# Two root-mean-square norms applied to products of the scaled stream, and the embeddings turned earlier

## The chip, the cores and the metric

The kernel runs on one core of one Trainium2 chip. The metric is the device time of one execution in microseconds (us); before the change it is 2161.09 us, the median of three runs (2159.89 to 2164.5).

## What is computed

Two transformer layers on 512 tokens of width 1024, and then a third layer with latent attention and a gated linear recurrence, all in float32. Only the end of the last layer matters here:

```python
x = x + jnp.concatenate([a, r], axis=-1) @ w_o[l]
h = rms_norm(x, g_ffn[l])
x = x + (jax.nn.silu(h @ w_gate[l]) * (h @ w_up[l])) @ w_down[l]
gate = jax.nn.sigmoid(rms_norm(x, g_ple[l]) @ w_ple_gate[l])
x = x + gate * (p[l].astype(x.dtype) @ w_ple_proj[l])
```

`rms_norm(x, g)` is `x * rsqrt(mean(x*x) + 1e-6) * g`, the mean over the 1024 columns of one token; `p` are the embeddings, 256 columns for each token. The factor of a token is the same for all its columns, so it can be applied to the outputs of a product as well as to its inputs.

## The kernel before

**The stream and the products.** The stream x is held transposed: eight tiles X[0..7], each 128 columns of the model by 512 tokens. A product multiplies one chunk of weights (8 x 128 rows by 256 columns, 1 MB) with the eight operand tiles and fills two PSUM banks of 128x512. To keep float32 accuracy each factor is split in two fp32r parts, high and low, and each of the 8 steps k does three matmuls for each of the two banks: high x high, low weights x high, high weights x low. That is 48 matmuls a product (`product`, line 672; matmuls on lines 685, 688 and 691). The operands lie in `H_hi` and `H_lo`.

**The weights.** SP loads chunk after chunk in the order of a plan into three raw buffers (`load_w`, line 561, issued on line 569): chunk i + 3 when chunk i is cut. ScalarE cuts the high part (line 1283), VectorE the low part (line 1767), each into two buffers, so that the cut of chunk i waits until the product of chunk i - 2 is done. `take(i)` in an engine's program cuts chunks i and i + 1 if they aren't yet. Every engine runs its instructions in the order written; semaphores are waited on in that order.

**Names for the first four products of the last feed-forward layer (ffn2).** In the plan they are `ffn2_gate0[0]`, `ffn2_up0[0]`, `ffn2_gate0[1]`, `ffn2_up0[1]`; here **G1, U1, G2, U2**. They use banks 0 and 1, 2 and 3, 0 and 1, 2 and 3. Ahead of them stand the four products of `mix_o`, behind ffn2's 22 gates and ups stand downs; the last eight, `ffn2_down1`, take half as many rows, two for each pair of banks. Then come `ple_proj` (the embeddings' projection: 48 matmuls into eight banks one after the other) and four `ple_gate` products.

**A norm before the change (n = 1 ahead of ffn2, n = 2 ahead of ple_gate).** `residual` on VectorE adds each pair of banks into X (line 1973); ScalarE squares the new tile (line 1309); GpSimd adds up squares 0 to 5 (`rms_gather`, line 2497, instruction on 2486). TensorE sums the columns of this and of squares 6 and 7 (`stream_sums`, line 1222, instruction on 722). VectorE makes the variance (1808), ScalarE the root (1534), VectorE the reciprocal (2162) and four diagonals (1843), and TensorE spreads them over a bank B[4] (`rms_spread`, line 969, instruction on 729). Then `rms_operand` (VectorE, line 2165) multiplies X, gain and B[4] into one of three tiles (2171), ScalarE rounds it to `H_hi` (1298), and VectorE (2176, odd d) or GpSimd (2481, even d) takes the low part. The product behind it starts when the first of these operands is there.

**The embeddings.** SP issues their load (line 627) ahead of the load of U2's weights:

```python
if i == where["ffn2_gate0"][0]:
    for s in due(seen, ("rms_low", 1, DT - 1)):
        e.wait_ge(*s)
    e.dma_start(view(e_home, 0, TT, 2 * P), t["p_2"].rearrange("l a (i p) d -> p (l a i) d", p=P)).then_inc(
        *mark(p_landed, "p"))
load_w(i + 3)
```

At i = G1, i + 3 is U2. Behind `ffn2_down1` TensorE transposes them (line 1239) into B[6] and B[7], ScalarE moves and splits them (1735, 1298), GpSimd takes the low part, and `ple_proj` starts (lines 1251, 1252 and 1255).

**The end.** ScalarE takes the sigmoid of each gate bank (1292), VectorE multiplies by the projection (2450) and adds to X (2453), TensorE transposes back (1268), and four DMAs store the result.

**Where the changed form is already in use.** The layer norms of the first layers (`norm_products`, line 779) scale the stream on ScalarE into `H_hi` (1330), take its low part on VectorE (1872), run the first two products on it, and scale what the banks hold (1886, 1889) when they are moved out.

Of the kernel before, what the change touches and what calls it, by code (L numbers as in the profile page):

```python
# [132 lines left out]
def program(nc, t, out):  # L133
    with ExitStack() as ctx:
# [244 lines left out]
        inv_dev, mean_dev, ln_full = G[10], G[11], G[21:24]  # L379
        norm_sum, norm_rows = stat[:, 232:240], E[18][0:4, :]  # L380
# [275 lines left out]
        def tensor_program(e):  # L656
# [15 lines left out]
            def product(i, hi, lo, hi_of, lo_of, start=True, stop=True, order=None, before=(), tiles_of=None):  # L672
# [5 lines left out]
                for k in order:  # L678
                    for b in range(n // P):
# [12 lines left out]
                        if last and stop:  # L692
                            ins.then_inc(*mark(bank_full, "full", pos + b))
                        elif last and b == n // P - 1:
                            ins.then_inc(*mark(bank_full, "half", i))
                        elif tiles_of is not None and b == n // P - 1:
                            ins.then_inc(*mark(tile_used, "tile_used", tiles_of, k))
                if tiles_of is not None:
                    marks.table[("tile_used", tiles_of, DT - 1)] = marks.table[("full", pos + n // P - 1)]
                if stop:  # L700
                    marks.table[("used", i)] = marks.table[("full", pos + n // P - 1)]
                else:
# [102 lines left out]
            def ffn(name, n_ln, hi_of, lo_of, norm=None):  # L805
                for part in range(2):
                    for j, g, u in ffn_chunks(name, part)[0]:
                        if norm is not None and part == 0 and j == 0:
                            norm_products(norm)
# [4 lines left out]
                        product(u, H_hi, H_lo, hi_of, lo_of)  # L814
                    residual(f"{name}_down{part}", 2, G_hi, G_lo, lambda f: ("ghi", name, FFN_PARTS[part][0] + f),
# [153 lines left out]
            def rms_spread(n):  # L969
                for s in due(seen, ("diag", "rms", n), (("normed", 3, DT - 1), ("emptied", place_of[where["mix_o"][1]]), ("rms_full", 1, DT - 1))[n]):  # L970
                    e.wait_ge(*s)
# [250 lines left out]
            def stream_sums(n):  # L1222
                for i, (sq, ready) in enumerate(((x_squares, ("sq_added", "rms", n, 5)), (sq_ring[1], ("sq", "rms", n, 6)),
                                                 (sq_ring[0], ("sq", "rms", n, 7)))):
                    for s in due(seen, ready, ("rms_var", 1) if n == 2 else ("emptied", place_of[where["mix_o"][1]] + 1)):
                        e.wait_ge(*s)
                    ins = column_sums(sq, P, i == 0, i == 2, B[5])
                ins.then_inc(*mark(sums_full, "rms_sums", n))

            stream_sums(1)  # L1230
            rms_spread(1)
            ffn("ffn2", None, lambda k: ("h", "rms", 1, k), lambda k: ("rms_low", 1, k))


            for k in range(2):
                for i in range(TT):
                    for s in due(seen, ("p",), ("emptied", place_of[where["mix_o"][-1]] + 1)):
                        e.wait_ge(*s)
                    ins = e.transpose(B[6 + k][:, i * P:(i + 1) * P], view(e_home, 0, TT, 2 * P)[:, i, k * P:(k + 1) * P], ident)
                ins.then_inc(*mark(turned_full, "p_turned", k))  # L1240
            stream_sums(2)
            i = where["ple_proj"][0]
            take(i)
            for d in range(DT):
                if d == DT // 2:
                    rms_spread(2)
                pos, c = place_of[i] + d, slice(d * P, (d + 1) * P)
                for k in range(2):
                    for s in due(seen, ("hi", i), ("lo", i), ("ghi", "p", k), emptied(pos)):
                        e.wait_ge(*s)  # L1250
                    e.matmul(bank_at(pos)[:, :], w_tile(i, False)[:, k, c], G_hi[k], start=k == 0, stop=False)
                    e.matmul(bank_at(pos)[:, :], w_tile(i, True)[:, k, c], G_hi[k], start=False, stop=False)
# [1400 lines left out]
```

## Time and profile before

| | us |
|---|---|
| median of three runs | 2161.09 |
| profiled execution, its own time | 2161.66 |
| its span, first to last instruction | 2159.9 |
| TensorE busy (share of the span) | 2026.9 (94%) |
| VectorE busy | 1037.0 (48%) |
| ScalarE busy | 698.2 (32%) |
| GpSimd busy | 361.6 (17%) |
| mean granted clock of TensorE | 0.965 |

The page names engines PE (TensorE matmuls), PEld (its weight loads), DVE (VectorE), ACT (ScalarE), POOL (GpSimd) and SP. Rows of a timeline begin with the start and the duration in us, from the start of the span; a row that ends in brackets tells how long its engine was idle before it and what ended that. Matmuls are pipelined: one lasts 0.39 us in the records, and they start 0.227 us apart at the full clock. L685 is line 685 of the kernel; a line is often that of a helper. The granted clock is 1.00 at 2.4 GHz and 0.50 at 1.2 GHz.

### The profile page before, as it was taken

To read this page: it belongs to the slowest core of one execution; us is meant where nothing else is said; L and a number is where in the kernel's file an instruction comes from. 1 tells how busy PE (TensorE), PEld (TensorE's weight loads), DVE (VectorE), ACT (ScalarE), POOL (GpSimd) and SP (SyncE) were. 2 spreads that over 40 slices of the span, in tenths; PEclk is the share of its full clock that TensorE was granted. 3 is DMA by queue.
4 is the path that set the end of the run, shared out by engine and by line. 5 is a ranking of instruction groups with operands and counts; after the bars stand their busy time and mean duration, and the time that the engine had idled before them with its cause. 6 is when DMAs were issued, how large, how long until landed. Compare 5 with 4: busy or idle time off the path is not lost.

```text
span 2159.9 us, 24207 instructions
## 1 busy us (share of the span) xinstructions
PE 2026.9 (94%) x9913; PEld 1663.5 (77%) x9913; DVE 1037.0 (48%) x1388; ACT 698.2 (32%) x939; POOL 361.6 (17%) x283
## 2 busy tenths in 40 slices
PE   4999889999999999999999998998977899999988
PEld 3888768888877777688888887976766788888877
DVE  5657764554557454573232245446565422232243
ACT  2222322122233544342212232445532322222242
POOL 2302341001033210252100032001101201000120
PEclk8999989999999999999999996999978899999999
DMA  8554255565432221123233231421201132332230
GB/s 326 195 195 156 98 176 185 190 214 191 150 103 85 79 98 59 40 83 113 74 104 104 80 92 32 136 83 39 75 14 59 47 123 85 96 109 90 86 98 39
DMA packets 186096, 237.60 MB, mean 110 GB/s; under 512 B 8680, under 2 KB 167154, under 8 KB 185730
## 3 DMA queue, kind: packets, MB, share of 16 engines
q1 hardware_dynamic: 184240, 234.94, 32.9%
q8 instruction: 78, 1.28, 0.3%
q10 hardware_dynamic: 1746, 1.11, 0.2%
q14 instruction: 32, 0.26, 0.0%
HBM read 231.80 MB, written 4.24 MB: 109 GB/s over the span
## 4 chain that ended last, share of the span: by engine, by line
PE 49%; DVE 4%; issue 1%; ACT 1%; POOL 0%; DVEq 0%; POOLq 0%; ACTq 0%
PE bank L691 12%; PE bank L688 12%; PE bank L685 12%; PE bank L722 2%; PE bank L1180 1%; PE bank L1083 1%; PE bank L1112 1%; PE bank L1176 1%; PE bank L1116 1%; PE bank L1115 1%; PE bank L1103 0%; PE bank L729 0%; DVE w_lo L1767 0%; PE bank L1088 0%; DVE scratch L2374 0%
## 5 line engine op out<-in xcount | busy, mean ns | idle before, releaser
L1767 DVE TENSOR_TENSOR w_lo<-w_raw,w_hi 128x2048 fp32r<-128x2048 f32 (+2 forms) x170 | 367.7, 2163 | 514.6 <-ACT w_hi L1283 503.2
L685 PE MATMUL bank<-operand_hi,w_hi 128*128 128x512 f32 x1464 | 577.6, 395 | 14.1 <-issue 4.5
L691 PE MATMUL bank<-operand_lo,w_hi 128*128 128x512 f32 x1464 | 574.6, 393 | 1.0 <-DVE operand_lo L1837 0.6
L688 PE MATMUL bank<-operand_hi,w_lo 128*128 128x512 f32 x1464 | 574.7, 393 | 0.5 <-DVE w_lo L1767 0.5
L1283 ACT ACTIVATE w_hi<-w_raw 128x2048 fp32r<-128x2048 f32 (+2 forms) x170 | 297.4, 1749 | 290.8 <-PE bank L691 171.8
L685 PEld LDWEIGHTS bank<-operand_hi,w_hi 128*128 128x128 f32 x1464 | 278.1, 190 | 74.3 <-issue 11.0
L691 PEld LDWEIGHTS bank<-operand_lo,w_hi 128*128 128x128 f32 x1464 | 277.5, 190 | 61.3 <-POOL operand_lo L2481 1.8
L688 PEld LDWEIGHTS bank<-operand_hi,w_lo 128*128 128x128 f32 x1464 | 278.0, 190 | 58.3 <-DVE w_lo L1767 1.0
L688 PE MATMUL bank<-hidden_hi,w_lo 128*128 128x512 f32 x664 | 261.6, 394 | 12.2 <-DVE w_lo L1767 12.1
L685 PE MATMUL bank<-hidden_hi,w_hi 128*128 128x512 f32 x664 | 262.3, 395 | 0.5 <-ACT w_hi L1283 0.5
L691 PE MATMUL bank<-hidden_lo,w_hi 128*128 128x512 f32 x640 | 251.1, 392 | 0.0
L2481 POOL TENSOR_TENSOR hidden_lo<-scratch,hidden_hi 128x512 fp32r<-128x512 f32 x76 | 98.7, 1321 | 906.2 <-DVE scratch L1998 774.0
L688 PEld LDWEIGHTS bank<-hidden_hi,w_lo 128*128 128x128 f32 x664 | 125.9, 190 | 41.9 <-DVE w_lo L1767 15.2
L1298 ACT ACTIVATE hidden_hi<-scratch 128x512 fp32r<-128x512 f32 x76 | 48.0, 632 | 324.0 <-DVE scratch L1998 270.1
L1292 ACT ACTIVATE scratch<-bank 128x512 f32<-128x512 f32 x91 | 53.8, 597 | 290.7 <-PE bank L691 280.9
L685 PEld LDWEIGHTS bank<-hidden_hi,w_hi 128*128 128x128 f32 x664 | 125.9, 190 | 28.2 <-ACT w_hi L1283 1.4
L691 PEld LDWEIGHTS bank<-hidden_lo,w_hi 128*128 128x128 f32 x640 | 121.6, 190 | 25.3
L1791 DVE SCALAR_TENSOR_TENSOR mod_acc<-mod_raw,c_act,mod_acc 128x1024 f32<-128x1024 f32 x87 | 114.7, 1318 | 7.7 <-DMA mod_raw<-in_w_ada_dram 5.9
L1998 DVE TENSOR_TENSOR scratch<-bank,scratch 128x512 f32<-128x512 f32 x62 | 42.4, 692 | 143.6 <-PE bank L691 143.6
L1309 ACT ACTIVATE scratch<-stream 128x512 f32<-128x512 f32 x56 | 35.1, 628 | 129.9 <-DVE stream L1862 71.2
L2486 POOL TENSOR_TENSOR scratch<-scratch 128x512 f32<-128x512 f32 x36 | 62.1, 1724 | 55.5 <-ACT scratch L1309 55.2
L1975 DVE SCALAR_TENSOR_TENSOR stream<-bank,modulations,stream 128x512 f32<-128x512 f32 x48 | 35.0, 748 | 54.6 <-PE bank L691 53.9
(363 smaller groups left out, 2371.3 us busy)
## 6 DMA issues: line engine op xcount, KB each, us to landing
mod_raw<-in_w_ada_dram SPq DMA_DIRECT2D x42, 1024.0 KB, 5.8
w_raw<-in_ffn_w_gate_dram SPq DMA_DIRECT2D x22, 1024.0 KB, 5.4
w_raw<-in_ffn_w_up_dram SPq DMA_DIRECT2D x22, 1024.0 KB, 5.3
w_raw<-in_conv_w_in_dram SPq DMA_DIRECT2D x12, 1024.0 KB, 5.2
w_raw<-in_ffn_w_down_dram SPq DMA_DIRECT2D x16, 768.0 KB, 4.5
w_raw<-in_w_in_dram SPq DMA_DIRECT2D x12, 1024.0 KB, 5.4
w_raw<-in_w_gate_dram SPq DMA_DIRECT2D x11, 1024.0 KB, 5.3
w_raw<-in_w_up_dram SPq DMA_DIRECT2D x11, 1024.0 KB, 5.3
```

The costliest lines, as they stand in the source:

```text
L685: e.matmul(bank, wh[:, k, c], hi[k], start=first, stop=False)
L688: e.matmul(bank, wl[:, k, c], hi[k], start=False, stop=False)
L691: ins = e.matmul(bank, wh[:, k, c], lo[k], start=False, stop=stop and last)
L722: ins = e.matmul(bank[:, c0 + i:c0 + i + 1], ap[0:rows_, i * P:(i + 1) * P], cst[0:rows_, C_ONES:C_ONES + 1], start=first and i == 0 and c ...
L1283: e.activation(w_hi[i % 2][:, 0:n], w_raw[i % 3][:, 0:n], ACT.Copy).then_inc(*mark(hi_cut, "hi", i))
L1292: e.activation(dst, bank_at(pos)[:, :], func, scale=scale).then_inc(*mark(act_moved, *event))
L1298: e.activation(dst, src, ACT.Copy).then_inc(*mark(act_operand, *event))
L1767: e.tensor_tensor(w_lo[i % 2][:, 0:n], w_raw[i % 3][:, 0:n], w_hi[i % 2][:, 0:n].bitcast(F32), ALU.subtract).then_inc(*mark(lo_cut, "lo", i))
L1791: e.scalar_tensor_tensor(out=acc[:, :], in0=w, scalar=ck, in1=acc[:, :], op0=ALU.mult, op1=ALU.add).then_inc(*mark(dve_mods, "mod_used" if ...
L1998: e.tensor_tensor(prod_ring[count % 4], bank_at(pos)[:, :], gate_ring[count % 4], ALU.mult).then_inc(*mark(dve_bank, "prod", name, count))
L2481: e.tensor_tensor(dst, full, hi.bitcast(F32), ALU.subtract).then_inc(*mark(pool_operand, *event))
L2486: e.tensor_tensor(dst, a, b, ALU.add).then_inc(*mark(pool_stream, *event))
```

## The change

For both norms the operand of the first products is the stream times the gain alone, cut into high and low part while the stream's tiles become ready. The token's factor is moved from B[4] into a tile `inv_rms` and multiplied into the banks.

For n = 1 only G1 and U1 work that way. G1 runs seven steps, then TensorE sums the squares, runs the eighth, two steps of U1, the spread, and the rest of U1. Meanwhile the operands are made as before, each as soon as U1 has used the tile that it overwrites (`tile_used`), and G2 and all behind it use those. For n = 2 all four gate products work on the scaled stream, and no normalised operand is made. GpSimd now adds up all eight squares. The embeddings are transposed at the end of ffn2's second part, ahead of `ffn2_down1`. The last gate product fills one bank after the other (`by_bank`). SP's program is not changed.

TensorE:

```diff
+            def rms_products():
+                i, u = where["ffn2_gate0"][0], where["ffn2_up0"][0]
+                take(i)
+                product(i, *raw_of(1), stop=False, order=range(DT - 1))
+                stream_sums(1)
+                product(i, *raw_of(1), start=False, order=[DT - 1])
+                take(u)
+                product(u, *raw_of(1), stop=False, order=range(2), tiles_of="rms")
+                rms_spread(1)
+                product(u, *raw_of(1), start=False, order=range(2, DT), tiles_of="rms")
...
             def stream_sums(n):
...
+                for s in due(seen, ("sq_added", "rms", n, DT - 1), ("rms_var", 1) if n == 2 else ("emptied", place_of[where["mix_o"][1]] + 1)):
+                    e.wait_ge(*s)
+                column_sums(x_squares, P, True, True, B[5]).then_inc(*mark(sums_full, "rms_sums", n))
...
+                    if norm == "rms" and part == 1:
+                        turn_p()
...
+            stream_sums(2)
+            for j, i in enumerate(where["ple_gate"]):
                 take(i)
-                product(i, H_hi, H_lo, lambda k: ("h", "rms", 2, k), lambda k: ("rms_low", 2, k))
+                product(i, *raw_of(2), by_bank=j == DT // 2 - 1)
+                if j == 0:
+                    rms_spread(2)
```

ScalarE, in `residual` (the wait on mix_o's last product ahead of U1's cut, and the scaled copy behind each square), and then its main order:

```diff
-                    if n_ln is not None and n_ln < 3 and i == where[name][-1]:
+                    if (rms == 1 or n_ln is not None and n_ln < 3) and i == where[name][-1]:
                         cut(i + 2)
...
+                                e.activation(H_hi[d], X[d], ACT.Identity, scale=rms_gain[rms][:, d:d + 1]).then_inc(
+                                    *mark(act_operand, "raw", "rms", rms, d))
...
             residual("mix_o", 1, rms=1)
             rms_root(1, "rms_root")
+            cut(where["ffn2_up0"][0] + 1)
+            inv_move(1)
             rms_operand(1)
-            ffn("ffn2", rms=2)
...
+            cut(where["ffn2_up0"][0] + 2)
+            ffn("ffn2", rms=2, norm="rms")
```

`rms_operand(1)` on ScalarE has the two Silus of G1's banks behind its third tile. ScalarE's `ffn` splits the two transposed tiles ahead of `ffn2_down1`, VectorE's takes their low parts.

VectorE:

```diff
+            def rms_lows(n, name, first, last):
+                for d in range(first, last):
...
+                    e.scalar_tensor_tensor(out=H_lo[d], in0=X[d], scalar=rms_gain[n][:, d:d + 1], in1=H_hi[d].bitcast(F32), op0=ALU.mult,
+                                           op1=ALU.subtract).then_inc(*mark(dve_operand, "raw_lo", "rms", n, d))
...
                 for c, i in enumerate(where[name]):
                     take(i)
+                    if rms is not None and c and c % parts == 0:
+                        rms_lows(rms, name, 2 * (c // parts) - 2, 2 * (c // parts))
...
+                    if n and d == 2:
+                        for b in range(2):
+                            rms_out(place_of[where["ffn2_gate0"][0]] + b, gate_ring[b], n, ("gate_in", "ffn2", b))
...
+            cut(where["ffn2_up0"][0] + 1)
+            rms_operand(1, rms_gain[1], lambda d: ("x_added", "mix_o", d))
+            cut(where["ffn2_up0"][0] + 2)
+            for b in range(2):
+                rms_out(place_of[where["ffn2_up0"][0]] + b, prod_ring[b], 1, ("up_in", "ffn2", b))
...
+                e.tensor_tensor(prod_ring[b], prod_ring[b], gate_ring[b], ALU.mult).then_inc(*mark(dve_bank, "prod", "ffn2", b))
...
             for j, i in enumerate(where["ple_gate"]):
                 take(i)
+                for b in range(2):
+                    d = 2 * j + b
+                    rms_out(place_of[i] + b, gate_ring[d % 4], 2, ("ple_in", d), ("x_last", d - 4) if d >= 4 else None)
```

`rms_out` waits for the bank and for `inv_rms` and multiplies them; its event is also the one that frees the bank.

## Rows read from the trace of the kernel before

**Rows 1.** The page, part 1: busy time, share of the span, instructions.

```profile
PE 2026.9 (94%) x9913; PEld 1663.5 (77%) x9913; DVE 1037.0 (48%) x1388; ACT 698.2 (32%) x939; POOL 361.6 (17%) x283
```

**Rows 2.** Timeline of PE from mix_o's end to G2: start, duration, instruction.

```profile
1708.80 2.87 PE L722 MATMUL bank<-constants,scratch 128*128 128x1 f32 x24
1713.29 2.08 PE L729 MATMUL bank<-diagonals,constants 128*128 128x128 f32 x8 [1.61 <-DVE diagonals L1843]
1716.92 0.76 PE L685 MATMUL bank<-operand_hi,w_hi 128*128 128x512 f32 x1 [1.55 <-issue]
...
1741.87 0.39 PE L685 MATMUL bank<-operand_hi,w_hi 128*128 128x512 f32 x1
```

**Rows 3.** Stretches: length; PE, PEld, DVE, ACT, POOL busy; PEclk, DMA share, GB/s.

```profile
1686.00:1690.00 4.00, 4.00 (x13) 3.17 (x14) 1.43 (x3) 3.03 (x3) 2.59 (x2) 0.66 0.76 231
...
1716.90:1722.90 6.00, 5.80 (x13) 4.13 (x14) 5.88 (x9) 3.74 (x6) 3.94 (x3) 0.50 0.00 1
```

**Rows 4.** Timeline of PE from ffn2_down1's end to the gate products.

```profile
2079.16 1.03 PE L1239 MATMUL bank<-constants,scratch 128*128 128x128 f32 x8
...
2091.89 1.05 PE L729 MATMUL bank<-diagonals,constants 128*128 128x128 f32 x8
...
2102.43 0.77 PE L685 MATMUL bank<-operand_hi,w_hi 128*128 128x512 f32 x1 [4.04 <-ACT scratch L1292]
```

**Rows 5.** Timelines of ACT and DVE in the gate products.

```profile
2115.81 1.28 ACT L1292 ACTIVATE scratch<-bank 128x512 f32<-128x512 f32 x2 [8.96 <-PE bank L691]
2126.69 1.28 ACT L1292 ACTIVATE scratch<-bank 128x512 f32<-128x512 f32 x2 [7.80 <-PE bank L691]
...
2151.13 0.69 DVE L2453 TENSOR_TENSOR stream<-stream,scratch 128x512 f32<-128x512 f32 x1
```

**Rows 6.** Timeline of ACT in ffn1's layer norm: a scaled copy, a square.

```profile
905.41 0.71 ACT L1330 ACTIVATE operand_hi<-stream,columns 128x512 fp32r<-128x512 f32 x1
906.02 0.61 ACT L1309 ACTIVATE scratch<-stream 128x512 f32<-128x512 f32 x1
```

**Rows 7.** Timelines of ACT, DVE and PE ahead of mix_o's third product.

```profile
1681.39 1.90 ACT L1283 ACTIVATE w_hi<-w_raw 128x2048 fp32r<-128x2048 f32 x1
1683.39 2.29 DVE L1767 TENSOR_TENSOR w_lo<-w_raw,w_hi 128x2048 fp32r<-128x2048 f32 x1 [2.57 <-ACT w_hi L1283]
1685.74 0.80 PE L688 MATMUL bank<-hidden_hi,w_lo 128*128 128x512 f32 x1 [1.89 <-DVE w_lo L1767]
```

**Rows 8.** Timelines of POOL, DVE and PE in ffn2_down1, at an odd product.

```profile
2052.97 2.67 POOL L2486 TENSOR_TENSOR scratch<-scratch 128x512 f32<-128x512 f32 x2 [11.69 <-ACT scratch L1309]
2054.77 2.22 DVE L1767 TENSOR_TENSOR w_lo<-w_raw,w_hi 128x1280 fp32r<-128x1280 f32 x1 [1.93 <-ACT w_hi L1283]
...
2058.98 0.39 PE L688 MATMUL bank<-hidden_hi,w_lo 128*128 128x512 f32 x1
```

**Rows 9.** Line 1872, low parts of scaled stream: duration ns min/median/max, first and last start.

```profile
L1872 DVE SCALAR_TENSOR_TENSOR operand_lo<-stream,columns,operand_hi x24: 750/1728/1783, 210.0 to 932.6; 128x512 fp32r<-128x512 f32 x24
```

**Rows 10.** Timeline of DVE, first and last operand of the norm ahead of ffn2.

```profile
1715.41 2.06 DVE L2171 SCALAR_TENSOR_TENSOR scratch<-stream,vectors,bank 128x512 f32<-128x512 f32 x3 [2.17 <-PE bank L729]
...
1724.24 0.69 DVE L2176 TENSOR_TENSOR operand_lo<-scratch,operand_hi 128x512 fp32r<-128x512 f32 x1 [0.70 <-ACT operand_hi L1298]
```

**Rows 11.** Timeline of SP: the issue of U2's load.

```profile
1725.42 0.46 SPq L569 DMA_DIRECT2D w_raw<-in_w_up_dram  x1
```

**Rows 12.** DMA issues (count, size, median us to landing): all, 1724 to 1728, 1656 to 1668.

```profile
w_raw<-in_w_up_dram SPq DMA_DIRECT2D x11, 1024.0 KB, 5.3
...
w_raw<-in_w_up_dram SPq DMA_DIRECT2D x1, 1024.0 KB, 7.1
...
w_raw<-in_w_gate_dram SPq DMA_DIRECT2D x1, 1024.0 KB, 11.2
```

**Rows 13.** Timeline of ACT at the second norm's root.

```profile
2085.28 1.28 ACT L1534 ACT_TABLE_LOAD   x1
2086.58 0.21 ACT L1534 ACTIVATE stats<-stats 128x4 f32<-128x4 f32 x1
```

More of the change, by code:

```diff
@@ L670, in take, with product @@
                     mod_sum(g // 4 - 1)
-            def product(i, hi, lo, hi_of, lo_of, start=True, stop=True, order=None, before=(), tiles_of=None):
+            def product(i, hi, lo, hi_of, lo_of, start=True, stop=True, order=None, before=(), tiles_of=None, by_bank=False):
                 _, kt, n, _ = plan[i]
@@ L677, in product @@
                 order = list(order or range(kt))
-                for k in order:
-                    for b in range(n // P):
+                both = range(n // P)
+                for ks, bs in [(order, (b,)) for b in both] if by_bank else [((k,), both) for k in order]:
+                    for k, b in [(k, b) for k in ks for b in bs]:
                         bank, c = bank_at(pos + b)[:, :], slice(b * P, (b + 1) * P)
@@ L1222, in stream_sums @@
             def stream_sums(n):
[L1223 to L1240, printed above, removed]
@@ new lines, in turn_p @@
+            def turn_p():
+                for k in range(2):
+                    for i in range(TT):
+                        for s in due(seen, ("p",), ("emptied", place_of[where["mix_o"][-1]] + 1)):
+                            e.wait_ge(*s)
+                        ins = e.transpose(B[6 + k][:, i * P:(i + 1) * P], view(e_home, 0, TT, 2 * P)[:, i, k * P:(k + 1) * P], ident)
+                    ins.then_inc(*mark(turned_full, "p_turned", k))
+            ffn("ffn2", None, lambda k: ("h", "rms", 1, k), lambda k: ("rms_low", 1, k), "rms")
@@ L1366, in ffn @@
                                   hidden_free(name, part, f))
+                    if norm == "rms" and part == 1:
+                        for k in range(2):
+                            split(p_hi[k], B[6 + k][:, :], ("ghi", "p", k), ("p_turned", k), ("used", where["ffn2_down0"][-1]))
                     residual(f"{name}_down{part}", 2, n_ln if part == 1 else None, rms if part == 1 else None)
@@ L1980, in residual @@
                                 ln_gather(n_ln, d)
+                if rms is not None:
+                    rms_lows(rms, name, DT - 2, DT)
+                if rms == 1:
+                    cut(where[name][-1] + 2)
                 if n_ln is not None and n_ln < 3:
@@ L2003, in ffn @@
                     down = f"{name}_down{part}"
+                    if norm == "rms" and part:
+                        for k in range(2):
+                            for s in due(seen, ("ghi", "p", k), ("used", where["ffn2_down0"][-1])):
+                                e.wait_ge(*s)
+                            e.tensor_tensor(p_lo[k], B[6 + k][:, :], p_hi[k].bitcast(F32), ALU.subtract).then_inc(*mark(dve_operand, "glo", "p", k))
                     residual(down, 2, gate, gate_event, n_ln if part else None,
-                             (lambda d: ("x_added", f"{name}_down0", d)) if part else x_ready)
+                             (lambda d: ("x_added", f"{name}_down0", d)) if part else x_ready, 2 if norm == "rms" and part else None)
             for b in rowbuf:
@@ L2497, in rms_gather @@
             def rms_gather(n):
-                for i in range(1, SUMMED):
+                for i in range(1, DT):
                     add(x_squares, x_squares, sq_ring[(i - 1) % 2], ("sq_added", "rms", n, i),
```

96 lines of the change are left out of this document (55 added, 41 removed).

## The prediction

> **What bounds the kernel now.** I read the page first: TensorE is busy 94% of the span [rows 1]. So a change pays where TensorE stands still or runs slowly, and costs where it makes TensorE wait. Both norms that the change touches are such places. The timeline of TensorE shows the first: after mix_o's last product come 24 column-sum instructions at 1708.80, 1.61 us of idling for the diagonals, a spread of 2.08 us, 1.55 us of idling for the first operand, and only then G1 [rows 2]. The table of stretches shows what follows such a gap: for six microseconds the granted clock is 0.50, the lower level of 1.2 GHz [rows 3]. The second place has the embeddings' transposes and the sums behind ffn2_down1, and 4.04 us of idling ahead of the gate products [rows 4].
>
> The measure for all that follows is one product at full pace: two like evacuations of undisturbed gate products lie 2126.69 - 2115.81 = 10.88 us apart, 0.227 us for each of 48 matmuls [rows 5].
>
> **First norm, what goes.** From 1708.80 (mix_o done) to 1741.87 (G2 starts) TensorE takes 33.1 us for G1 and U1 [rows 2]; at full pace two products are 21.8. After the change G1 starts at once on the scaled stream. The sums shrink from 24 to 8 instructions (2.87/3, 0.9 at most) and stand ahead of G1's last step; the spread stands inside U1 and costs 1.0, as where TensorE is warm [rows 4]. Is everything there in time? ScalarE waits until about 1710 for mix_o's end, cuts U1 (1.90), then has square, copy, square, copy, whose starts lie 0.6 us apart [rows 6, 7]: done by 1714.4; GpSimd's last two adds, 1.3 each [rows 8], by 1716. G1, from 1710 on, is in its first seven steps until 1719.5, so the sums don't wait. The diagonals come 1.6 us after the sums [rows 2]; G1's last step and two of U1 cover 4.1. VectorE's two low parts (0.75 us at the least, 1.78 at the most [rows 9]) and U1's low cut end by 1718.5, before U1 starts at 1721.8. So 33.1 becomes 21.8 + 0.9 + 1.0 = 23.7: **-9.4 us**.
>
> **First norm, what comes.** (a) On ScalarE two scaled copies now stand ahead of the cut for mix_o's third product, 0.6 us each, and TensorE already waits for that cut and its low part, 1.89 us [rows 7]. Nothing covers it: **+1.2**. As the idling grows to 3.1 us, the clock may also stay low longer. Behind this wait the clock is 0.66 over 4 us, some 2.7 us of half clock; behind the gap at G1 it is 6 us [rows 3]. Bounds 0 and (6 - 2.7)/2 = 1.6; I take **+0.8**, the middle, as 3.1 us is the idling of neither row. Later copies meet cuts with 3 us of room.
>
> (b) The load of U2's weights. SP's program is unchanged: ahead of this load it waits for the last low part of this norm, issues the embeddings' load, and then this one. Before, that low part ended at 1724.93 [rows 10], and U2 ran only at 1752.75 (1741.87 + 10.88). Now the normalised operands come late, since the spread stands behind G1, and TensorE comes early. Let S be the end of the spread. TensorE is through with U1's last six steps and G2 at S + 8.2 + 10.9 = S + 19.1. Against it:
> - ScalarE moves the spread, 0.6 as an evacuation takes [rows 5], and a hand-over: S + 0.7.
> - Eight operands are made; before, 1715.41 to 1724.93, 9.5 us [rows 10]. Now two evacuations of G1 on VectorE lie between, 0.65 each: S + 11.5.
> - SP issues U2's load 0.5 later, and it landed 7.1 us after its issue, behind the embeddings; the median of such loads is 5.3 [rows 11, 12]: S + 19.1.
> - The high cut takes 1.90 and the low cut 2.29 [rows 7]. On VectorE U1's evacuation, which frees U2's bank, stands behind that cut, 0.7: S + 24.1 with the hand-overs.
>
> So TensorE idles 5.0 us, where before there was none. The nearest row is the 4.04 us ahead of the gate products: there the first bank was evacuated 13.4 us after the start (2102.43 to 2115.81), where 10.5 is full pace, 2.9 lost to the clock [rows 4, 5]. Together **+8.0**, most of what this norm gains. Bounds: 0, if the load lands 5 us sooner, and 13, if the transfers behind it, now free to be issued straight after it, share its bandwidth.
>
> One duration in that chain has a second price. VectorE's low part of the fourth operand waits for ScalarE, which first loads a table for G1's two Silus. A load is 1.28 us, and the square root behind one started 0.02 us after its end [rows 13]; the sum goes by that. The Trainium skill, ScalarE: Activation LUTs, section What ACT_TABLE_LOAD costs, adds a drain of 1.38 us to every switch of tables. The trace disagrees with that drain; by it, as an estimate, U2's load would be issued 1.4 us later and the kernel take 1.4 us more.
>
> **Second norm.** Before, from 2079.16 (down1 done) to 2151.82, the last sum into the stream, is 72.7 us [rows 4, 5]. After: projection 10.9, sums 0.9, four gate products 43.5, spread 1.0, drain 0.2, and at the end VectorE's five instructions instead of four (0.69 each [rows 5], 3.4): 59.9. **-12.8.** Checks: the projection comes back to its first bank at 2079.2 + 10.9/2 = 2084.6. By then ScalarE has two squares and two copies (2.4), the cut of the first gate weights (1.9) and this bank's evacuation (0.6) behind it, 4.9 us after down1's end: 2084.1, so 0.5 us to spare. Root, diagonals and the second cut lie under the first gate product. By-bank order brings forward bank 6 alone; bank 7 sets the end.
>
> The transposes are not gone: their 1.0 us [rows 4] moves to the end of ffn2's last up, **+1.0**. The two splits that they bring hold up ScalarE by 1.2 us, ahead of the cut for down1's second product; this starts only 30 matmuls, 6.8 us, after the transposes, and high and low cut need about four. In ffn2_down1 the copies push the odd cuts by 1.2: their low part ended at 2056.99 beside GpSimd's adds, now 2058.2, and TensorE wants it at 2058.98 [rows 8]. Covered by 0.8 us: 0. If that cover goes, see the last rival.
>
> **Sum.** -9.4 + 1.2 + 0.8 + 8.0 - 12.8 + 1.0 = -11.2. The profiled execution took 2161.66 us (span 2159.9 and 1.8 around it), 0.57 above the median of 2161.09. 2161.66 - 11.2 = 2150.5; as a median **2149.9**. About 0.2%, 4.3 us, is what a measurement here can tell from no change.
>
> **Rivals.**
> - *The load is in time* (20%): the operand chain or the landing is 5 us quicker, U2 waits for nothing and the clock holds: 2149.9 - 8.0 = 2141.9. For it: the median of 5.3 us. Against: every step of the chain has a row. A stall of 1 or 2 us without a fall of the clock lies between.
> - *The load is later still* (16%): the next two weight loads now follow within 1 us. A load behind the stream's reload took 11.2 us [rows 12], so queueing counts. Up to 5 us more: 2154.9.
> - *Nothing is won* (5%): TensorE stops ahead of the sums or the spread for as long as now, because squares, adds and low parts come later than I have them; about 2160.
> - *Slower* (4%): in ffn2_down1, at the three odd cuts behind copies, the low part comes too late. It decides once it comes more than 0.8 us later than I have it. Each stall costs its overrun, and 2.9 more if the clock falls: at 2.5 us over, 3 x 5.4 = 16.2, hence 2166.1. For it: low parts of this form took 1.73 in the median and 0.75 at the least [rows 9]. Against: the new low parts stand behind this cut in VectorE's order, and the adds should end as it starts. The Trainium skill, SBUF — State Buffer, section Who interferes with whom, has a VectorE instruction with two SBUF inputs and a GpSimd one that reads SBUF block each other for a whole instruction; the rows of both lengths agree with a block of about one us.
>
> **Chances and range.** The forecast has 55%, and 2147 to 2153 on its own. The range must hold 8 in 10: down to 2141.5 it takes in the load in time, up to 2155 the later one. Faster by over 0.2% (below 2156.8) are the first three cases, 0.55 + 0.20 + 0.16 = 0.91; same is 0.05, slower 0.04.
>
> **What would show it.** Right: no gap on TensorE from mix_o's last product through U1; the embeddings' load issued some 12 us after the spread; then one gap of about 5 us at U2, put down to U2's cut or to the evacuation behind it, with a clock of 0.50 after it; no gap from down1 to the last gate product. Wrong: no gap at U2 (the load is in time), gaps inside ffn2_down1 (the copies delay the cuts), or one ahead of the sums.

## The result, and the profile after

| kernel | median us (lowest to highest, runs) |
|---|---|
| before | 2161.09 (2158.56 to 2164.50, 5) |
| changed | 2150.84 (2147.53 to 2154.21, 5) |

The ratio, estimated from all the executions and not from the two medians, is 0.995, with a 95% interval of 0.9933 to 0.9967: the changed kernel is faster, by 10.3 us in the medians, against a forecast of 2149.9. The profiled execution of the changed kernel took 2148.44 us (span 2146.6). One line of its page, part 1, answers to [rows 1]; TensorE's share is the same, its busy time 6.4 us less and its instructions 32 fewer, the sums that fell away:

```profile
PE 2020.5 (94%) x9881; PEld 1659.2 (77%) x9881; DVE 1048.9 (49%) x1406; ACT 702.9 (33%) x947; POOL 360.7 (17%) x281
```

The line numbers have moved: products are now at L690 to L696 (685 to 691 before), sums L727, spread L734, evacuations to VectorE with the scaling L2223, sums into the stream L2526, the embeddings' transposes L1256, the output's L1287.

**TensorE.** The timeline of PE of the changed kernel: start, duration, instruction, and in brackets the idling ahead of it and who ended it.

```profile
1684.19 0.50 PE L690 MATMUL bank<-hidden_hi,w_hi 128*128 128x512 f32 x1 [1.60 <-ACT w_hi L1302]
1686.58 0.50 PE L693 MATMUL bank<-hidden_hi,w_lo 128*128 128x512 f32 x1 [1.90 <-DVE w_lo L1803]
...
1709.89 0.39 PE L690 MATMUL bank<-operand_hi,w_hi 128*128 128x512 f32 x1
...
1719.41 0.94 PE L727 MATMUL bank<-constants,scratch 128*128 128x1 f32 x8
...
1724.44 1.05 PE L734 MATMUL bank<-diagonals,constants 128*128 128x128 f32 x8
...
1733.51 0.39 PE L690 MATMUL bank<-operand_hi,w_hi 128*128 128x512 f32 x1
...
1749.27 0.76 PE L690 MATMUL bank<-operand_hi,w_hi 128*128 128x512 f32 x1 [4.71 <-DVE scratch L2223]
...
2022.73 1.03 PE L1256 MATMUL bank<-constants,scratch 128*128 128x128 f32 x8
...
2137.88 4.59 PE L1287 MATMUL bank<-constants,stream 128*128 128x128 f32 x25 [1.00 <-DVE stream L2526]
```

Two lines of the kernel before belong beside it, the first wait at mix_o's third product and the output's transposes:

```profile
1683.34 0.50 PE L685 MATMUL bank<-hidden_hi,w_hi 128*128 128x512 f32 x1 [0.53 <-ACT w_hi L1283]
...
2151.88 2.95 PE L1268 MATMUL bank<-constants,stream 128*128 128x128 f32 x25 [1.00 <-DVE stream L2453]
```

Read it against these and [rows 2, 4, 7]. Ahead of mix_o's third product TensorE waits twice, 1.60 for the high cut, where it was 0.53, and 1.90 for the low one, as before. G1 (1709.89) follows mix_o without a bracket; the eight sums and the spread stand in the stream of products with none either, and G2 starts 23.6 us after G1, where it took 33.1 from mix_o's end. U2 has the one large bracket, 4.71 us. The transposes (2022.73) have no bracket, and from there to the gate products' last matmul there is none at all. The last line, the output's transposes, took 4.59 us instead of 2.95, behind the same 1.00 us of waiting.

**Stretches** of the changed kernel; the columns are those of [rows 3].

```profile
1687.00:1691.00 4.00, 4.00 (x12) 3.12 (x11) 2.06 (x4) 2.51 (x5) 1.66 (x2) 0.57 0.83 253
...
1710.00:1744.00 34.00, 34.00 (x160) 28.40 (x159) 19.37 (x26) 15.77 (x20) 8.46 (x6) 1.00 0.17 53
...
1749.30:1755.30 6.00, 6.00 (x21) 4.70 (x22) 2.43 (x4) 4.04 (x5) 2.92 (x2) 0.76 0.58 183
...
2023.00:2078.00 55.00, 55.00 (x248) 45.66 (x246) 23.21 (x24) 19.77 (x24) 9.05 (x7) 1.00 0.35 110
2078.00:2134.50 56.50, 56.44 (x257) 46.66 (x255) 26.91 (x34) 21.62 (x27) 2.92 (x2) 1.00 0.10 34
...
2138.00:2140.00 2.00, 2.00 (x10) 2.00 (x11) 1.12 (x2) 0.60 (x1) 0.00 (x0) 0.50 0.06 23
```

Behind the waits at mix_o's third product the mean clock over four microseconds is 0.57, where it was 0.66 [rows 3]. From G1 to G2's end TensorE is busy 34.00 of 34 us at a granted clock of 1.00 (2.4 GHz); before, the first six microseconds of G1 ran at 0.50 [rows 3]. ffn2_down1 (2023 to 2078) and the second norm with its gate products (2078 to 2134.5) are busy throughout, also at 1.00. Behind the gap at U2 the mean over six microseconds is 0.76, so the clock was at half, 1.2 GHz, for 2 x 0.24 x 6 = 2.9 us, which costs half of that, 1.4. The output's transposes begin at 0.50.

**The chain to U2**, first from SP's timeline, then from those of DVE and ACT.

```profile
1737.29 0.37 SPq L631 DMA_DIRECT2D scratch<-in_p_dram  x1
1737.75 0.46 SPq L573 DMA_DIRECT2D w_raw<-in_w_up_dram  x1
1738.30 0.53 SPq L573 DMA_DIRECT2D w_raw<-in_w_gate_dram  x1
1738.93 2.43 SPq L573 DMA_DIRECT2D w_raw<-in_w_up_dram  x1
```

```profile
1729.26 1.28 ACT L1569 ACT_TABLE_LOAD   x1
1730.56 1.22 ACT L1569 ACTIVATE scratch<-scratch 128x512 f32<-128x512 f32 x2
...
1736.57 0.69 DVE L2237 TENSOR_TENSOR operand_lo<-hidden_scratch,operand_hi 128x512 fp32r<-128x512 f32 x1 [0.70 <-ACT operand_hi L1317]
...
1744.21 1.91 ACT L1302 ACTIVATE w_hi<-w_raw 128x2048 fp32r<-128x2048 f32 x1 [7.68 <-DMA w_raw<-in_w_up_dram]
...
1746.23 2.29 DVE L1803 TENSOR_TENSOR w_lo<-w_raw,w_hi 128x2048 fp32r<-128x2048 f32 x1 [8.96 <-ACT w_hi L1302]
1748.44 0.68 DVE L2223 TENSOR_TENSOR scratch<-bank,hidden_scratch 128x512 f32<-128x512 f32 x1
```

The last low part ends at 1736.57 + 0.69 = 1737.26; 0.03 us later SP is free of its wait and issues the embeddings' load, then U2's. The weights' first user is the high cut at 1744.21, whose wait a DMA ended. High cut, low cut, evacuation follow one another, and U2 (1749.27) starts 0.15 us after the evacuation ends. The table of DMA issues tells how long the load took from its issue to its landing, first here and then in e2, which is described further down:

```profile
w_raw<-in_w_up_dram SPq DMA_DIRECT2D x1, 1024.0 KB, 6.4
...
w_raw<-in_w_up_dram SPq DMA_DIRECT2D x1, 1024.0 KB, 5.3
```

**By stages.** Executions already differ by some microseconds ahead of the change: the first sum of mix_o into the stream started between 1679.12 and 1684.06 in the ten profiles of this study, in programs that are alike up to that point. So besides the ratios I compare stages of the profiled executions, each from the start of one VectorE sum to the start of another:
- *mix_o*: first sum of mix_o's first pair to first sum of its last;
- *ffn2*: from there to the first sum of ffn2_down0;
- *down*: from there to the last pair of ffn2_down1;
- *second norm*: from there to the very last sum into the stream;
- *end*: from there to the end of the span.

| kernel | mix_o | ffn2 | down | second norm | end | sum |
|---|---|---|---|---|---|---|
| before | 28.87 | 158.19 | 212.16 | 72.46 | 8.77 | 480.45 |
| changed | 30.19 | 155.08 | 213.05 | 59.59 | 9.47 | 467.38 |
| difference | +1.32 | -3.11 | +0.89 | -12.87 | +0.70 | -13.07 |

### The profile page after: what moved, and what is told of

The parts are those of the page before. It is cut to its first block and busy times, and to the rows that moved or that the text cites. A ratio compares the mean times of both kernels' runs of the same rounds, so it can differ in the third digit from the quotient of the medians.

```text
span 2146.6 us, 24161 instructions
## 1 busy us (share of the span) xinstructions
PE 2020.5 (94%) x9881; PEld 1659.2 (77%) x9881; DVE 1048.9 (49%) x1406; ACT 702.9 (33%) x947; POOL 360.7 (17%) x281
## 3 DMA queue, kind: packets, MB, share of 16 engines
q1 hardware_dynamic: 184240, 234.94, 33.1%
q8 instruction: 78, 1.28, 0.2%
## 5 line engine op out<-in xcount | busy, mean ns | idle before, releaser
L690 PE MATMUL bank<-operand_hi,w_hi 128*128 128x512 f32 x1464 | 576.5, 394 | 13.2 <-DVE scratch L2223 4.7
L696 PE MATMUL bank<-operand_lo,w_hi 128*128 128x512 f32 x1464 | 573.1, 391 | 0.8 <-DVE operand_lo L1873 0.6
L690 PEld LDWEIGHTS bank<-operand_hi,w_hi 128*128 128x128 f32 x1464 | 277.1, 189 | 73.1 <-issue 9.8
L696 PEld LDWEIGHTS bank<-operand_lo,w_hi 128*128 128x128 f32 x1464 | 276.5, 189 | 60.3 <-DVE operand_lo L1873 1.2
L693 PE MATMUL bank<-hidden_hi,w_lo 128*128 128x512 f32 x664 | 262.2, 395 | 12.3 <-DVE w_lo L1803 12.1
L690 PE MATMUL bank<-hidden_hi,w_hi 128*128 128x512 f32 x664 | 263.2, 396 | 1.6 <-ACT w_hi L1302 1.6
L696 PE MATMUL bank<-hidden_lo,w_hi 128*128 128x512 f32 x640 | 252.2, 394 | 0.0
L690 PEld LDWEIGHTS bank<-hidden_hi,w_hi 128*128 128x128 f32 x664 | 126.5, 191 | 29.5 <-ACT w_hi L1302 2.5
L696 PEld LDWEIGHTS bank<-hidden_lo,w_hi 128*128 128x128 f32 x640 | 121.8, 190 | 25.5
L1311 ACT ACTIVATE scratch<-bank 128x512 f32<-128x512 f32 x81 | 47.7, 597 | 246.2 <-PE bank L696 235.9
L2559 POOL TENSOR_TENSOR scratch<-scratch 128x512 f32<-128x512 f32 x40 | 67.9, 1697 | 78.8 <-ACT scratch L1328 78.3
```

The costliest lines, as they stand in the source:

```text
L690: e.matmul(bank, wh[:, k, c], hi[k], start=first, stop=False)
L693: e.matmul(bank, wl[:, k, c], hi[k], start=False, stop=False)
L696: ins = e.matmul(bank, wh[:, k, c], lo[k], start=False, stop=stop and last)
L1311: e.activation(dst, bank_at(pos)[:, :], func, scale=scale).then_inc(*mark(act_moved, *event))
L2559: e.tensor_tensor(dst, a, b, ALU.add).then_inc(*mark(pool_stream, *event))
```

## The experiments

The theory: both norms give what was worked out, and the first gives most of it back at U2, since SP's queue holds U2's load behind a wait for this norm's last operand. The rivals: the load is late for another reason (the transfers behind it share its bandwidth; its slot is not free earlier); the copies on ScalarE cost more than the gap; the gain is the second norm's alone. The experiments start from the changed kernel. All their stages stand in one table behind them.

**a_again: the changed kernel once more**.

> The changed kernel itself once more, beside the others on one chip. Expected as measured before: about 2150.8 (2147.5 to 2154.2), gap at U2 of 4.7 us.

Measured: 2150.18 us (2149.69 to 2154.39, 6 runs), ratio 0.9947 (0.9932 to 0.9962). The kernel before, run beside this one, e1, e2 and e5, has a median of 2164.01. In its timeline of PE:

```profile
1684.90 0.50 PE L690 MATMUL bank<-hidden_hi,w_hi 128*128 128x512 f32 x1 [1.60 <-ACT w_hi L1302]
1687.29 0.80 PE L693 MATMUL bank<-hidden_hi,w_lo 128*128 128x512 f32 x1 [1.89 <-DVE w_lo L1803]
...
1750.74 0.77 PE L690 MATMUL bank<-operand_hi,w_hi 128*128 128x512 f32 x1 [4.65 <-DVE scratch L2223]
```

The gaps are the same to 0.1 us. What differs is the first matmul behind the wait at mix_o's third product: 0.80 us here, 0.50 in the first profile. With the same wait the clock fell sooner in this execution and stayed low longer: over twelve microseconds from the end of the first wait its mean is 0.72, and 0.86 in the first profile. mix_o's stage took 31.00 us, 0.8 more.

**e1_load_first: U2's load ahead of the wait** on SP.

```diff
+                load_w(i + 3)
                 if i == where["ffn2_gate0"][0]:
                     for s in due(seen, ("rms_low", 1, DT - 1)):
                         e.wait_ge(*s)
                     e.dma_start(view(e_home, 0, TT, 2 * P), t["p_2"].rearrange("l a (i p) d -> p (l a i) d", p=P)).then_inc(
                         *mark(p_landed, "p"))
-                load_w(i + 3)
```

> Edit: SP issues the load of U2's weights ahead of its wait for the norm's last low part and of the embeddings' load; nothing else is changed. Theory (the order on SP makes U2 late): the 4.7 us gap on TensorE at U2 and the half clock behind it are gone, 6.3 us less than the changed kernel, about 2144.5. Rival A (the chain of operands and evacuations on VectorE makes U2 late, the load only looks last): the gap stays at over 3 us, about 2150. Rival B (the load loses to the transfers around it): a gap of 1 to 2 us stays.

Measured: 2146.32 us (2145.62 to 2147.48, 6 runs), ratio 0.9924 (0.9911 to 0.9937). SP's timeline and a stretch of this kernel, the one in which U2 starts:

```profile
1709.50 0.37 SPq L573 DMA_DIRECT2D w_raw<-in_w_up_dram  x1
1740.86 0.37 SPq L632 DMA_DIRECT2D scratch<-in_p_dram  x1
```

```profile
1743.00:1749.00 6.00, 6.00 (x28) 4.99 (x27) 3.89 (x5) 2.57 (x5) 2.55 (x2) 1.00 1.10 361
```

The slot was free long before: the load goes out at 1709.50, 31 us ahead of the embeddings' load, which still waits. TensorE is busy 6.00 of 6 us at a clock of 1.00; the gap is gone, and so is the fall behind it. The stage ffn2 takes 148.74 us, 6.34 less than in the changed kernel: 4.71 of idling, 1.4 of half clock, and 0.2 that the two leave. That stage is also the first norm without its new stall: 158.19 - 148.74 = 9.45 us won. In the medians this is some 4 us better than a_again, run beside it, and all six executions are faster than a_again's fastest; the stage table, which leaves out what happened ahead of mix_o, puts the profiled pair at 6.6. With one profile for each kernel, why the two differ is not settled.

**e2_wait_load_p: the wait stays, but U2's load goes ahead of the embeddings'.**

```diff
                 if i == where["ffn2_gate0"][0]:
                     for s in due(seen, ("rms_low", 1, DT - 1)):
                         e.wait_ge(*s)
+                load_w(i + 3)
+                if i == where["ffn2_gate0"][0]:
                     e.dma_start(view(e_home, 0, TT, 2 * P), t["p_2"].rearrange("l a (i p) d -> p (l a i) d", p=P)).then_inc(
                         *mark(p_landed, "p"))
-                load_w(i + 3)
```

> Edit: SP's wait for the norm's last low part stays ahead of U2's load, but the embeddings are loaded behind that load instead of in front of it. Theory (the wait is the greater part): U2's weights land about 1.5 us sooner, so the gap at U2 shrinks from 4.7 to about 3.2 us, and the time by 1.5 to 3 us, about 2148.5. Rival B (the embeddings in front are the cause): the gap goes, about 2144.5. If neither the wait nor the embeddings matter, the gap stays at 4.7 us.

Measured: 2150.12 us (2146.35 to 2151.19, 6 runs), ratio 0.9939 (0.9926 to 0.9953). Its timeline of PE at U2:

```profile
1751.37 0.47 PE L691 MATMUL bank<-operand_hi,w_hi 128*128 128x512 f32 x1 [3.06 <-DVE scratch L2224]
...
1752.61 0.64 PE L691 MATMUL bank<-operand_hi,w_hi 128*128 128x512 f32 x1 [0.30 <-DVE scratch L2224]
```

The idling is 3.06 + 0.30 = 3.36 instead of 4.71. So the embeddings' load, which stood in front, accounts for 1.35 us of it and the wait for the rest. U2's load landed 5.3 us after its issue here, although three more loads were issued within 1.7 us behind it, and 6.4 in the changed kernel, behind the embeddings'. So in these runs what stands in front delays it and what follows does not. The stage took 154.25, only 0.83 less, where 1.5 to 3 were expected: behind the shorter gap the half clock was no shorter (a mean of 0.72 over six microseconds). The median is not to be told from a_again's. A reorder behind the wait is no mend; the load has to leave the wait's shadow.

**e5_second_only: the first norm as it was before the change, the second as changed.** The core of the edit: the first norm's products are taken on the normalised stream again, and the copies, Silus and scalings of G1 and U1 fall away with it.

```diff
-                        if norm is not None and part == 0 and j == 0:
-                            if norm == "rms":
-                                rms_products()
-                            else:
-                                norm_products(norm)
+                        if norm is not None and norm != "rms" and part == 0 and j == 0:
+                            norm_products(norm)
...
+            stream_sums(1)
+            rms_spread(1)
             ffn("ffn2", None, lambda k: ("h", "rms", 1, k), lambda k: ("rms_low", 1, k), "rms")
...
-                    if (rms == 1 or n_ln is not None and n_ln < 3) and i == where[name][-1]:
+                    if n_ln is not None and n_ln < 3 and i == where[name][-1]:
...
-            residual("mix_o", 1, x_ready=lambda d: ("x_back",), rms=1)
+            residual("mix_o", 1, x_ready=lambda d: ("x_back",))
```

> Edit: the norm ahead of ffn2 and its sums as before the change, the second norm and the embeddings as changed. Theory: the second norm is worth 12.9 us from down1's end to the last sum, less 0.9 for the transposes and 0.7 at the end, so about 2149.8, no slower than the changed kernel with both; the first norm then brings 1 to 2 us net. Rival (the first norm carries the gain, the second little): about 2159.

Measured: 2152.96 us (2147.84 to 2154.59, 6 runs), ratio 0.9952 (0.9937 to 0.9966), which holds the changed kernel's own 0.995. The median lies 3.2 us above the expected one, as the kernel before was slower in this company too: 11.1 us lie between the two, 11.5 by the stages, where 11.3 were expected. mix_o and ffn2 together took 28.85 + 158.18 = 187.03 us, as before the change (187.06); the second norm took 59.59, as changed. So nearly the whole gain of the change is the second norm's. The first nets 187.03 - 185.27 = 1.8 us in the first profile of the changed kernel and 0.8 in a_again's.

**e3_cut_first: ScalarE cuts the weights of mix_o's third product ahead of the first pair's scaled copies.**

```diff
+                                if rms == 1 and d == 1:
+                                    cut(i + 2)
-                                for s in due(seen, ("x_added", name, d), ("used", where["ffn2_up1"][-1]) if rms == 2 else None):
-                                    e.wait_ge(*s)
-                                e.activation(H_hi[d], X[d], ACT.Identity, scale=rms_gain[rms][:, d:d + 1]).then_inc(
-                                    *mark(act_operand, "raw", "rms", rms, d))
+                                for x in (range(d - 1, d + 1) if d == 1 else () if d == 0 else (d,)) if rms == 1 else (d,):
+                                    for s in due(seen, ("x_added", name, x), ("used", where["ffn2_up1"][-1]) if rms == 2 else None):
+                                        e.wait_ge(*s)
+                                    e.activation(H_hi[x], X[x], ACT.Identity, scale=rms_gain[rms][:, x:x + 1]).then_inc(
+                                        *mark(act_operand, "raw", "rms", rms, x))
```

> Edit: at mix_o's first pair ScalarE cuts the third product's weights behind the two squares and ahead of the two scaled copies. Theory (the copies ahead of that cut cost TensorE their own length): from the pair's add to the end of mix_o 1.1 us less, the idling ahead of the third product's first matmul back from 1.60 to about 0.5 us; in all about 1.2 us less than the changed kernel, 2149.0 to 2149.6. Rival (the wait is for something else, the low cut or the load): no change of the 1.60 us.

Measured: 2147.62 us (2145.25 to 2152.29, 5 runs), ratio 0.9934 (0.9921 to 0.9947). The kernel before, run beside this one, e4, e6 and e7, has a median of 2162.23; the changed kernel was not run beside these four, so they are held against it by stages and by ratios to the kernel before. Timeline of PE at the third product and at U2, and the six microseconds behind the latter:

```profile
1687.95 0.50 PE L690 MATMUL bank<-hidden_hi,w_hi 128*128 128x512 f32 x1 [0.53 <-ACT w_hi L1302]
1690.35 0.79 PE L693 MATMUL bank<-hidden_hi,w_lo 128*128 128x512 f32 x1 [1.89 <-DVE w_lo L1806]
...
1752.64 0.77 PE L690 MATMUL bank<-operand_hi,w_hi 128*128 128x512 f32 x1 [4.59 <-DVE scratch L2226]
```

```profile
1752.70:1758.70 6.00, 6.00 (x15) 4.59 (x16) 2.44 (x4) 4.03 (x5) 2.91 (x2) 0.54 0.59 186
```

The first wait is 0.53 us again, as in the kernel before, and mix_o's stage 28.85 us, as before the change: the copies' cost is won back whole. But the stage behind it took 156.19 us, 1.1 more than in the changed kernel, with the same gap at U2: the clock was low for 2 x 0.46 x 6 = 5.5 us there, instead of 2.9. So this execution shows little of its gain in the total, and the median is not clearly apart from the changed kernel's.

**e4_tail: in the last gate product VectorE finishes bank 6 (scaling, product, sum) before it touches bank 7.**

```diff
-                for b in range(2):
-                    d = 2 * j + b
-                    rms_out(place_of[i] + b, gate_ring[d % 4], 2, ("ple_in", d), ("x_last", d - 4) if d >= 4 else None)
-                for b in range(2):
+                for bs in ((0,), (1,)) if j == DT // 2 - 1 else ((0, 1),):
+                    for b in bs:
+                        d = 2 * j + b
+                        rms_out(place_of[i] + b, gate_ring[d % 4], 2, ("ple_in", d), ("x_last", d - 4) if d >= 4 else None)
+                    for b in bs:
...
```

> Edit: at the last gate product VectorE finishes bank 6 (scale, product, sum) before it turns to bank 7, instead of scaling both first. Theory (VectorE's five instructions behind the last matmul set the end): two instructions, 1.3 us, leave the end; if the half clock at the final transposes comes from the longer idling ahead of them, it goes too, 0.7 us more: from down1's last add to the last add 58.3 instead of 59.6 us, and 8.8 instead of 9.5 from there to the end; about 2148.4. Rival (TensorE or ScalarE sets the end): no change.

Measured: 2147.47 us (2145.95 to 2151.37, 5 runs), ratio 0.9932 (0.992 to 0.9945). The last instructions of VectorE, first in the changed kernel, then in this one:

```profile
2134.48 0.69 DVE L2223 TENSOR_TENSOR scratch<-bank,scratch 128x512 f32<-128x512 f32 x1 [4.75 <-PE bank L696]
2135.09 0.68 DVE L2523 TENSOR_TENSOR scratch<-scratch 128x512 f32<-128x512 f32 x1
2135.80 0.69 DVE L2526 TENSOR_TENSOR stream<-stream,scratch 128x512 f32<-128x512 f32 x1
2136.41 0.68 DVE L2523 TENSOR_TENSOR scratch<-scratch 128x512 f32<-128x512 f32 x1
2137.13 0.69 DVE L2526 TENSOR_TENSOR stream<-stream,scratch 128x512 f32<-128x512 f32 x1
```

```profile
2134.31 0.69 DVE L2223 TENSOR_TENSOR scratch<-bank,scratch 128x512 f32<-128x512 f32 x1 [2.63 <-PE bank L696]
2135.70 0.69 DVE L2524 TENSOR_TENSOR scratch<-scratch 128x512 f32<-128x512 f32 x1 [0.70 <-ACT scratch L1784]
2136.43 0.69 DVE L2527 TENSOR_TENSOR stream<-stream,scratch 128x512 f32<-128x512 f32 x1
```

Five instructions behind the last matmul became three, but the two that left had been covering ScalarE's sigmoid of bank 7; it now shows as 0.70 us of idling. From the scaling's start to the last sum's it is 2.12 us instead of 2.65: 0.53 won, where the two instructions are 1.4 long. The second half of the expectation failed: the final transposes still took 4.62 us, and the stage behind the last sum 9.17 instead of the expected 8.8. So the edit is worth 0.5 us, not 2.0.

**e7_no_by_bank: the last gate product in the common order of its steps**, `by_bank=False` where the change has `by_bank=j == DT // 2 - 1`.

> Edit: the last gate product alternates between its banks as the others do. Theory (bank 7 sets the end, so the order changes nothing as VectorE's program stands): from down1's last add to the last add 59.6 us as with it, within 0.3; the time as the changed kernel's. Rival (the by-bank order carries part of the second norm's gain): 1 us or more slower.

Measured: 2148.85 us (2147.62 to 2152.91, 5 runs), ratio 0.9938 (0.9925 to 0.9952). The second norm's stage is 59.70 us instead of 59.59. The order by bank is worth 0.1 us here: bank 7 sets the end in both.

**e6_all: e1, e3 and e4 in one kernel.**

> Edit: U2's load issued ahead of the wait, the third product's cut ahead of the copies, and bank 6 finished first, together. Theory: the three gains add up, 6.3 + 1.2 + 2.0 = 9.5 us less than the changed kernel, about 2141. Rival (one of them is taken back by the next wait): 2143 to 2146.

Measured: **2140.55 us** (2137.98 to 2142.42, 4 runs), ratio 0.9897 (0.9884 to 0.9911). This beats both kernels: 21.7 us below the median of the kernel before (2162.23), and its interval lies below that of the changed kernel. By the stages it is 22.0 us (458.43 against 480.45). Of the 9.0 us against the first profile of the changed kernel (467.38), 1.3 are e3's, 6.3 e1's and 0.5 e4's; the last 0.7 are the output's transposes, which ran at full clock in this execution (2.95 us) and not in e4's (4.62), though both have the same end.

| kernel | mix_o | ffn2 | down | second norm | end | sum |
|---|---|---|---|---|---|---|
| a_again | 31.00 | 155.19 | 213.05 | 59.59 | 9.53 | 468.36 |
| e1_load_first | 30.98 | 148.74 | 213.06 | 59.59 | 9.41 | 461.78 |
| e2_wait_load_p | 30.19 | 154.25 | 213.05 | 59.60 | 8.73 | 465.82 |
| e5_second_only | 28.85 | 158.18 | 213.05 | 59.59 | 9.28 | 468.95 |
| e3_cut_first | 28.85 | 156.19 | 213.05 | 59.59 | 8.76 | 466.44 |
| e4_tail | 30.15 | 155.05 | 213.05 | 59.06 | 9.17 | 466.48 |
| e7_no_by_bank | 31.02 | 155.21 | 213.07 | 59.70 | 9.56 | 468.56 |
| e6_all | 28.85 | 148.74 | 213.05 | 59.05 | 8.74 | 458.43 |

## Why the prediction was right

- **First norm, what goes** (-9.4): right. G1 to G2 took 23.62 us where 23.7 was forecast, and e1, which has this norm without the stall, puts it at 9.45. The parts were as worked out: sums 0.94, spread 1.05, no gap, clock at 1.00.
- **Copies ahead of mix_o's third cut** (+1.2 and +0.8 for the clock): the wait was right, the clock's price is not one number. The idling grew by 1.07 us, at the high cut; the wait for the low cut stayed as it was. The prediction had one wait of 1.89 us that grows to 3.1; there are two, 0.53 and 1.89 before, 1.60 and 1.90 after, with one matmul between. In time the stage cost 1.3 us in three profiles (changed, e2, e4) and 2.1 in three others (a_again, e1, e7): the same waits, a different stretch at half clock. In the first three the mean clock over twelve microseconds is 0.86, as in the kernel before; in the others it is 0.72. The +0.8 lies between the two prices, 0.25 and 1.06. e3 shows that the order on ScalarE causes the wait.
- **U2's late load** (+8.0): the mechanism was right in every step, and the time of each within half a microsecond. With the end of the spread at 1725.49 the last operand was forecast 11.5 us behind it and came after 11.8; U2's load was issued 12.3 behind it, where 12.0 was forecast; U2 started 23.8 behind it, forecast 24.1. Two durations were off and in part cancel: the operands took 0.3 us longer, the landing 6.4 us instead of 7.1. What was mis-sized is the price of the clock, 2.9 forecast and 1.4 to 1.6 measured in the changed kernel's two profiles; together 6.3 to 6.5 instead of 8.0. In e3, with nearly the same gap, it was 2.8; so the forecast's 2.9 is the price of the costlier case, and the cheaper one came. That the wait on SP is the cause, e1 and e2 show.
- **The table load** in that chain: the Silu starts 0.02 us after the load's end (1729.26 + 1.28 = 1730.54, then 1730.56), and the load 0.01 us after the end of what stands ahead of it (1727.30 + 1.95):

```profile
1727.30 1.95 ACT L1317 ACTIVATE operand_hi<-hidden_scratch 128x512 fp32r<-128x512 f32 x3 [1.16 <-DVE hidden_scratch L2232]
```

  The Trainium skill, ScalarE: Activation LUTs, section What ACT_TABLE_LOAD costs, adds a drain of 1.38 us; the trace has no room for it on either side of the load, and U2's load went out 12.3 us behind the spread, where the sum without it said 12.0.
- **Second norm** (-12.8): right, -12.87 by the stages, and it is nearly all that the change wins as it stands (e5). No step of the gate products was late: 56.44 of 56.50 us busy.
- **Transposes** (+1.0): right, +0.89 in the stage down.
- **ffn2_down1's odd cuts** (0): right, and with more room than reckoned. At the product that answers to [rows 8] the low part of the weights took 1.49 us, where it had taken 2.22 beside GpSimd's adds; the push by the copies brought it behind them:

```profile
2054.72 1.49 DVE L1803 TENSOR_TENSOR w_lo<-w_raw,w_hi 128x1280 fp32r<-128x1280 f32 x1 [3.01 <-ACT w_hi L1302]
2056.13 1.41 DVE L2002 SCALAR_TENSOR_TENSOR operand_lo<-stream,vectors,operand_hi 128x512 fp32r<-128x512 f32 x2
```

  Two low parts of the stream take 1.41 us here, and 3.04 in the first norm, where two of GpSimd's adds run beside them:

```profile
1712.72 3.00 POOL L2559 TENSOR_TENSOR scratch<-scratch 128x512 f32<-128x512 f32 x2 [10.01 <-ACT scratch L1328]
...
1713.22 3.04 DVE L2002 SCALAR_TENSOR_TENSOR operand_lo<-stream,vectors,operand_hi 128x512 fp32r<-128x512 f32 x2 [2.44 <-ACT operand_hi L1370]
```

  The Trainium skill, SBUF — State Buffer, section Who interferes with whom, says that a VectorE instruction with two SBUF inputs contends with a GpSimd instruction that reads SBUF; the two durations agree with it. So the last rival had both lengths of the low part right, but the place of the longer one wrong: at these cuts the adds no longer run.
- **The end** (0 forecast, +0.70 measured): not in the prediction at all. The output's 25 transposes took 4.59 us instead of 2.95, of which 0.70 show in the stage. No instruction that the change adds is needed for it: with the same wait ahead of them (1.00 to 1.07 us) they took 2.95 in e2, e3 and e6, and 4.29 to 4.62 in a_again, e1, e4, e5 and e7. Whether the change makes the slower case more frequent, the one profile of the kernel before can't tell.

Of the rivals, *the load is in time* is refuted for the change, and e1 shows what it would have been worth: 18.7 us less than before by the stages, where the rival had 19.2. *Later still* is refuted by the landing in 6.4 us, and e2, with 5.3, shows that the loads behind do not delay it; *nothing won* and *slower* are refuted by stretches without a gap. The sum of the stages is -13.07 us in the first profile and -12.09 in a_again, for a forecast of -11.2. U2's price makes 1.7 and 1.6 of the difference, mix_o's 0.7 in the first profile alone, and the end takes 0.7 to 0.8 back. That the median came within 1 us of the forecast is partly luck: the five executions of the changed kernel span 6.7 us, and the medians of the two kernels lie 10.3 us apart in the first result, 13.8 where a_again ran.

## What to carry to other kernels

A change that brings a consumer forward must be followed into every queue that it overtakes: here a DMA queue's program was untouched, but a wait in it, harmless before, became the latest thing on the path and took 6.3 of 9.45 us back. A load that needs nothing of a wait belongs ahead of it; the edit is one line. And where executions of one program spread more than the effect, compare stages between two instructions that both kernels have, and let the medians confirm the sum.

## What the runs showed of the hardware that had not been expected

- The granted clock does not answer alike to the same idling. Behind a gap of 4.59 to 4.71 us at U2 it was at half for 2.9 us (changed kernel, mean 0.76 over 6 us) and for 5.5 (e3, mean 0.54). At mix_o's third product, with the same two waits, the first matmul behind the second took 0.50 us in the changed kernel, e2 and e4, 0.79 to 0.80 in a_again, e1 and e7.
- The same holds at the end of the kernel. Behind the same 1.0 to 1.1 us of waiting the last 25 transposes ran at full clock in some profiles and at half in others. In e6's timeline of PE the line reads

```profile
2132.61 2.95 PE L1287 MATMUL bank<-constants,stream 128*128 128x128 f32 x25 [1.07 <-DVE stream L2530]
```

  against 4.59 in the changed kernel and 4.62 in e4, which has the same end. What decides it stays open: the wait ahead of it doesn't, and no run here was made to tell. By the stages it moves the time by 0.4 to 0.8 us at the end, 0.8 at mix_o and 1.0 to 1.1 at U2, so 2 to 3 us between executions that do the same.
- A load in SP's queue was delayed by what had been issued ahead of it and not by what followed: U2's took 6.4 us behind the embeddings' and 5.3, the median of such loads [rows 12], with three more issued straight behind it (e2). There the loads behind it took 8.7 us for the next gate's weights and 11.1 for the next up's.
